# Order of the prologue's tables and casts, the first PSUM bank of each front, and where the mask products are made, in a decoder layer on eight cores

## The chip, the cores and the metric

The kernel runs on the 8 cores of one Trainium2 chip. Each core computes 4 of the 32 sequences and reads and writes nothing of another core; all use the same memory. The time is that of the slowest core in device microseconds. Engines: TensorE (PE in the rows; PEld its weight loads), VectorE (DVE), ScalarE (ACT), GpSimd (POOL), and SyncE (SP), which here only issues DMAs. GpSimd issues DMAs too: all those that cast f32 to bf16, and the staging of keys.

## What is computed

```
ada = silu(c) @ w_ada + b_ada                      # 6 x 1024 per sequence: shift, scale, gate, twice
h = modulate(rmsnorm(x, g_mix), shift_a, scale_a)
gq, gk, gv, gr, gg, mq, mk, mv = split(h @ w_in)   # w_in 1024 x 3088
o_gla  = gla_mixer(...)      # chunked gated linear attention, 4 heads, gated by silu(gr)
o_moba = moba_mixer(...)     # 8 heads; each query sees its own block of 256 keys and the
                             # 3 best of the blocks before; T5 bias; softmax
x = x + gate_a * (concat(o_gla, o_moba) @ w_out)
h = modulate(rmsnorm(x, g_mlp), shift_m, scale_m)
x = x + gate_m * (relu(h @ w_ff1)**2 @ w_ff2)
return rmsnorm(x, g_final)
```

x is 32 x 2048 x 1024 in f32; the MLP is 4096 wide. Matrix products take bf16 operands, those for `ada` and the tables f32.

## The kernel before

**Blocks.** A core works on 16 blocks of 512 tokens (4 sequences of 4). T = n % 4 is a block's place in its sequence. For each block n there is a *front* and then 64 *ticks*. The front has the products K, Q, V with w_in, for n > 0 the output projection of block n-1 (`op`, eight groups), then gr and gv (four groups each, alternating), and `qk` (four groups). In the ticks the block's scores (`sc`), value products (`pv`) and GLA steps run between the MLP products of block n-1 (`f1` in ticks 0 to 31, `f2` in 32 to 63), while x of block n+1 is loaded, normalised (`st`, `rs`, `xs`), transposed by DMA (`xt`) and scaled (`hs`, on the DVE). The scaling for the MLP (`hs` of kind 1) is on ScalarE, ahead of `qk` in the list and so ahead of the first exponentials.

**One list orders everything.** `Plan` writes a list of items. Each engine walks the same list and does its part of each item; SP does too, with weight loads pulled forward to the point where their slot is free. An engine never overtakes in its own order: an instruction that waits holds all behind it.

**PSUM.** Eight banks. In the front they are taken in turn from ring A (4, 5, 6, 0, 1, 2, 3, 7), beginning with the entry that `self.turn["A"]` names. In the ticks the scores use banks 0 and 1, the value sums 2 and 3, GLA 6 and 7, `f1` 4 and 5, `f2` 4 to 7. `begin` waits until the bank's last user has let it go.

**The prologue** (before block 0's front; `Plan.__init__`). w_ada comes in 12 slices of 2 MB. `aw` j loads slice j into one of two buffers, and waits for the product (`am`) of slice j-2; `at` transposes the result. h of block 0 needs slices 0 to 3. `tab` h makes a Toeplitz table of the position bias of head h: a DVE product, two matmuls (line 954), two exponentials, a store to memory. Tables 0 to 3 are made in the prologue, 4 to 7 between the Q groups of block 0. SP's list has the two first slices, x of block 0, tables 0 and 1, slice 2, the four transposes (line 820), slice 3, tables 2 and 3.

**Casts** (GpSimd's queue). w_in has six parts of 512 columns. Three are cast straight into the weight slots (`cast_to_slot`: K's 2064, Q's 1552, V's 2576) and stored from there (`store_slot`); three (`cast_w_in`: 1024 for gr, 512 for gv, 0 for qk) go from memory to memory and are loaded into a slot later by SP (line 844), which waits for the cast. `slices_in(j)` makes GpSimd wait until slices j and j-1 have landed. w_out, w_ff1 and w_ff2 follow, each held back by a later slice or a matmul.

**The mask.** In blocks with T = 2 or 3, the choice of key blocks is added as rows to the query operand `Qa`. One product (`mt`, after the first gr and gv) puts the rows in PSUM. ScalarE makes four 64-partition products from it and the DVE four more, one for each pair of heads; the DVE frees the bank. The first scores wait for both.

## Time and profile before

| | |
|---|---|
| median of 3 runs | 3713.45 us (3711.42 to 4134.0) |
| the profiled execution | 3713.04 us, span 3711.2 us |
| spans of the 8 cores in it | 3699.2 to 3711.2 us |
| mean granted clock of TensorE | 0.974 to 0.976 |
| busy: TensorE, DVE, ScalarE, GpSimd | 93%, 51%, 54%, 12% |
| DMA | 615.25 MB, mean 166 GB/s |

All rows of this document are of core 4, the slowest. A row of the timeline has a start, a duration, the engine, the line of the kernel, what it writes and reads, a count of merged instructions, and in brackets how long the engine was idle before it and what ended that. L991 covers K, Q, qk and f1; L998 covers V, gr and gv; L963 is the product of a slice. A row in us is read from the start of the span.

### The profile page before, as it was taken

The numbers are of one execution on the slowest core, as the hardware profiler recorded it, in microseconds if no ns is written. First come the engines' busy times: TensorE is split into PE (matmuls) and PEld (weight loads), VectorE is DVE, ScalarE is ACT, GpSimd is POOL, SyncE is SP. The second block draws the span as 40 slices with busy tenths as digits, with TensorE's granted clock in tenths as the row PEclk, the third lists the DMA queues.
The fourth block names the chain that finished last, engine by engine and source line by source line (L and its number), as shares of the span: only waits on it lengthen the run. The fifth ranks groups of instructions, "written<-read, shape, count | busy, mean of one in ns | idle before, by whom it ended". The sixth has DMA issues, their size and how long they took to land.

```text
span 3711.2 us, 61811 instructions; the slowest of 8 cores (3699.2 to 3711.2 us)
## 1 busy us (share of the span) xinstructions
PE 3451.0 (93%) x17127; PEld 1600.9 (43%) x17462; DVE 1881.6 (51%) x4003; ACT 2011.2 (54%) x4018; POOL 427.8 (12%) x500
## 2 busy tenths in 40 slices
PE   4848989999999999999999999999999999999988
PEld 2324444444444444444444444444444444444433
DVE  2344455454555555465455446465365546446432
ACT  1435547466563746656563646646554554756531
POOL 1000011021100102021010102111010102102110
PEclk7969999999999999999999999999999999999999
DMA  9998964553546364463556446454454536364343
GB/s 225 212 192 186 185 212 133 176 164 107 193 145 214 127 204 151 140 199 104 164 170 202 151 153 188 138 181 123 134 195 163 196 139 191 128 206 132 106 167 135
DMA packets 240900, 615.25 MB, mean 166 GB/s; under 512 B 150975, under 2 KB 152335, under 8 KB 188852
## 3 DMA queue, kind: packets, MB, share of 16 engines
q1 hardware_dynamic: 222484, 562.95, 47.5%
q0 software_dynamic: 18096, 48.34, 8.0%
q8 instruction: 164, 2.69, 0.3%
q14 instruction: 156, 1.28, 0.1%
HBM read 549.43 MB, written 62.13 MB: 165 GB/s over the span
## 4 chain that ended last, share of the span: by engine, by line
PE 71%; ACT 8%; DMA 7%; issue 6%; DVE 6%; SPq 2%; POOL 1%; ACTq 0%; DVEq 0%; POOLq 0%
PE ps L991 27%; PE ps L1026 22%; PE ps L1148 6%; PE ps L1136 5%; PE ps L998 4%; ACT s_Pt L1340 2%; PE ps L1016 2%; SPq L820 2%; DMA s_R<-x 1%; DMA s_hT<-x 1%; ACT s_arena L1204 1%; DMA wb_in<-w_in 1%; DMA s_x<-w_ada 1%; DMA s_wslot<-wb_in 1%; DMA s_hT<-s_arena 1%
## 5 line engine op out<-in xcount | busy, mean ns | idle before, releaser
L991 PE MATMUL ps<-s_hT,s_wslot 128*128 128x512 bf16 x5481 | 1282.6, 381 | 52.2 <-DVE s_hT L1431 31.1
L1340 ACT ACTIVATE s_Pt<-ps,s_nbias 128x512 bf16<-128x512 f32 (+3 forms) x1280 | 727.1, 620 | 453.6 <-PE ps L1136 431.2
L1026 PE MATMUL ps<-s_wslot,s_arena 128*128 128x512 bf16 x4016 | 925.4, 380 | 4.5 <-issue 0.2
L991 PEld LDWEIGHTS ps<-s_hT,s_wslot 128*128 128x128 bf16 x5632 | 537.1, 98 | 664.9 <-issue 73.5
L1026 PEld LDWEIGHTS ps<-s_wslot,s_arena 128*128 128x128 bf16 x4096 | 399.9, 98 | 467.9 <-issue 5.2
L1632 DVE TENSOR_TENSOR s_arena<-s_arena 128x512 bf16<-128x512 bf16 x512 | 232.6, 455 | 597.5 <-ACT s_arena L1355 590.4
L1355 ACT ACTIVATE s_arena<-ps 128x512 bf16<-128x512 f32 x448 | 265.9, 595 | 357.5 <-PE ps L991 356.7
L1148 PE MATMUL ps<-s_Pt,s_Vint 128*128 128x512 bf16 (+3 forms) x1249 | 339.2, 350 | 26.7 <-DVE s_Pt L1605 11.2
L998 PE MATMUL ps<-s_wslot,s_hT 128*128 128x512 bf16 x1507 | 342.1, 383 | 17.3 <-DMA s_wslot<-wb_in 9.7
L1136 PE MATMUL ps<-s_Qa,s_R 128*128 128x512 bf16 (+3 forms) x888 | 254.4, 357 | 45.3 <-ACT s_Pt L1340 30.8
L763 POOL TENSOR_TENSOR s_x<-s_R,s_rp 128x512 f32<-128x512 f32 x112 | 143.5, 1305 | 1265.1 <-DVE s_rp L1526 1265.1
L1605 DVE TENSOR_TENSOR s_Pt<-s_Pt,s_Mown 128x256 bf16<-128x256 bf16 (+1 forms) x512 | 129.3, 261 | 287.6 <-ACT s_Pt L1340 275.6
L1620 DVE RECIPROCAL s_den<-s_den 128x128 f32<-128x128 f32 x256 | 234.3, 935 | 11.7 <-ACT s_den L1350 9.2
L1204 ACT ACTIVATE s_arena<-s_x 128x1024 bf16<-128x1024 f32 x120 | 126.5, 1054 | 205.6 <-DVE s_x L1645 194.6
L998 PEld LDWEIGHTS ps<-s_wslot,s_hT 128*128 128x128 bf16 x1536 | 149.0, 99 | 204.0 <-issue 33.9
L1016 PE MATMUL ps<-s_wslot,s_attnT 128*128 128x512 bf16 x992 | 226.8, 379 | 2.9 <-issue 1.7
L1148 PEld LDWEIGHTS ps<-s_Pt,s_Vint 128*128 128x128 bf16 x1280 | 123.2, 98 | 156.2 <-issue 53.8
L1643 DVE TENSOR_TENSOR s_rp<-ps,s_gate_m 128x512 f32<-128x512 f32 x128 | 88.5, 691 | 165.7 <-PE ps L1026 160.8
L1136 PEld LDWEIGHTS ps<-s_Qa,s_R 128*128 128x128 bf16 x896 | 87.4, 98 | 173.3 <-issue 81.4
L1016 PEld LDWEIGHTS ps<-s_wslot,s_attnT 128*128 128x128 bf16 x1024 | 95.8, 98 | 121.5 <-issue 12.9
L922 POOL DMA_DIRECT2D s_R<-s_Kt x112 | 61.7, 551 | 731.8 <-PE ps L1136 718.4
L754 POOL TENSOR_TENSOR s_attnT<-s_attnT,s_goutT 128x512 bf16<-128x512 bf16 x60 | 63.0, 1050 | 701.4 <-ACT s_attnT L1330 701.4
(188 smaller groups left out, 3161.2 us busy)
## 6 DMA issues: line engine op xcount, KB each, us to landing
s_wslot<-wb SPq DMA_DIRECT2D x256, 1024.0 KB, 5.1
s_wslot<-wb_in SPq DMA_DIRECT2D x93, 1024.0 KB, 5.6
s_R<-x SPq DMA_DIRECT2D x98, 512.0 KB, 8.3
s_wslot<-wb_out SPq DMA_DIRECT2D x32, 1024.0 KB, 6.8
out<-s_x SPq DMA_DIRECT2D x60, 512.0 KB, 4.1
wb<-w_ff POOLq DMA_DIRECT2D x16, 1024.0 KB, 33.6
s_hT<-x SPq DMA_DIRECT2D x30, 512.0 KB, 8.1
s_R<-s_Kt POOLq DMA_DIRECT2D x224, 64.0 KB, 2.9
```

Of the source, the lines that this page charges most:

```text
L763: e.tensor_tensor(out=xsum(g)[:, tt, ch * 512:(ch + 1) * 512], in0=R[:, tt, ch * 512:(ch + 1) * 512], in1=rp[i % 2][:], op=ALU.add).then_i ...
L991: mm = e.matmul(ps[k][:, :], lhsT=wv(sl)[:, kc, c0:c0 + 128], rhs=hT[w][:, kc, :], start=(kc == 0), stop=(kc == 7))
L998: mm = e.matmul(ps[k][:, :], lhsT=hT[0][:, kc, tt * 128:(tt + 1) * 128], rhs=wv(sl)[:, kc, :], start=(kc == 0), stop=(kc == 7))
L1016: mm = e.matmul(ps[k][:, :], lhsT=attnT[:, kc, tt * 128:(tt + 1) * 128], rhs=wv(sl)[:, kc, :], start=(kc == 0), stop=(kc == 7))
L1026: mm = e.matmul(ps[k][:, :], lhsT=uT[:, fc, tt * 128:(tt + 1) * 128], rhs=wv(sl)[:, fl, :], start=(fc == 0), stop=(fc == 31), skip_group_c ...
L1136: e.matmul(ps[k][:, lo:TB], lhsT=keys, rhs=Qa[par][:, pr, lo:TB], start=True, stop=True).then_inc(full[k], 1)
L1148: e.matmul(ps[ka][:, lo:TB], lhsT=Vint[:, kt, vcol:vcol + 128], rhs=Pt[:, (2 * st + par) % NPT, lo:TB], start=first, stop=last, skip_group ...
L1204: e.activation(out=junk, in_=src, func=AF.Square, scale=1.0 / 32.0, accum_out=ms[w][:, tt:tt + 1]).then_inc(ms_done[w], 1)
L1340: e.activation(out=Pt[:, (2 * st + par) % NPT, lo:TB], in_=ps[k][:, lo:TB], func=AF.Exp, bias=nbias[:, h:h + 1], scale=1.0).then_inc(free[ ...
L1355: e.activation(out=uT[:, fc, :], in_=ps[k][:, :], func=AF.Relu).then_inc(free[k], 1)
L1620: e.reciprocal(out=den[:, q * 128:(q + 1) * 128], in_=den[:, q * 128:(q + 1) * 128]).then_inc(rc_s, 1)
L1632: e.tensor_tensor(out=uT[:, fc, :], in0=uT[:, fc, :], in1=uT[:, fc, :], op=ALU.mult).then_inc(usq, 1)
```

## The change

It has five parts.

1. Prologue: tables 0 and 1 go behind the products of slices 0 and 1 (with j = 1), tables 2 and 3 behind that of slice 2 (j = 2).
2. GpSimd's queue: after the first slot cast, nothing is issued until slices 2 and 3 have landed; then the other two slot casts, and the rest as before.
3. The front takes its banks from entry 4 of ring A (bank 1) for T = 0, n > 0, and from entry 3 (bank 0) for T = 2 and 3; block 0 and T = 1 keep entry 0 (bank 4).
4. The DVE scales h of the next block in tick 59 instead of 60, ahead of the first residual of `f2`'s second half.
5. The mask: ScalarE copies the PSUM rows to `on_` (free at that time) and lets the bank go; GpSimd makes all eight products from there. The first scores wait for GpSimd.

```diff
@@ Plan.__init__
-        self.tab(0)
-        self.tab(1)
...
-            if j == 1:
-                self.tab(2)
-                self.tab(3)
+            if j in (1, 2):
+                self.tab(2 * j - 2)
+                self.tab(2 * j - 1)
@@ Plan.front
-        self.turn["A"] = 0
+        self.turn["A"] = (4 if n else 0, 0, 3, 3)[T]
@@ Plan.ticks
-                if t == 60:
+                if t == 59:
                     add(("hs", n + 1, 0))
@@ gpsimd
             cast_to_slot(0)
...
-            slices_in(1)
+            slices_in(3)
             cast_to_slot(1)
+            cast_to_slot(2)
             store_slot(0)
-            cast_to_slot(2)
-            slices_in(3)
             cast_w_in(1024)
...
+                elif kind == "mt":
+                    g = it[1]
+                    freed(e, ("mt", g))
+                    for pr in range(4):
+                        e.tensor_scalar(out=Qa[0][64:128, pr, :], in0=on_[64:128, :], scalar1=cf[64:128, 332 + 2 * pr:333 + 2 * pr], scalar2=None,
+                                        op0=ALU.mult).then_inc(mt_s, 1)
+                        e.tensor_scalar(out=Qa[1][0:64, pr, :], in0=on_[0:64, :], scalar1=cf[0:64, 333 + 2 * pr:334 + 2 * pr], scalar2=None,
+                                        op0=ALU.mult).then_inc(mt_s, 1)
@@ tensor, the first scores of a block with T >= 2
-                            freed(e, ("mt", g))
+                            e.wait_ge(mt_s, 8 * masked(g) + 8)
@@ scalar, mt
-                    for pr in range(4):
-                        ac = e.activation(out=Qa[0][64:128, pr, :], in_=ps[k][64:128, :], func=AF.Identity, scale=cf[64:128, 332 + 2 * pr:333 + 2 * pr])
-                    ac.then_inc(mt_s, 1)
+                    ready(e, ("btr", 4 * g - 1))
+                    e.activation(out=on_[:], in_=ps[k][:, :], func=AF.Copy).then_inc(free[k], 1)
```

The DVE's `mt` branch, which made the products for `Qa[1]` and freed the bank, is removed.

TensorE's order in the prologue. L954 are tables, L963 the products of slices (8 matmuls each), L970 the transposes of their results, L991 is K of block 0. Before:

```order
L954 MATMUL ps<-s_x 128x384 x2
L954 MATMUL ps<-s_x,s_ts 128x384 x2
L963 MATMUL ps<-s_arena,s_cactT 4x512 x16
L970 MATMUL ps<-s_cf,s_gate_m 128x4 x4
L954 MATMUL ps<-s_x 128x384 x2
L954 MATMUL ps<-s_x,s_ts 128x384 x2
L963 MATMUL ps<-s_arena,s_cactT 4x512 x8
L970 MATMUL ps<-s_cf,s_gate_m 128x4 x4
L963 MATMUL ps<-s_arena,s_cactT 4x512 x8
L970 MATMUL ps<-s_cf,s_gate_m 128x4 x8
L991 MATMUL ps<-s_hT,s_wslot 128x512 x40
```

TensorE there, in the changed kernel (its lines stand some five further down):

```order
L968 MATMUL ps<-s_arena,s_cactT 4x512 x16
L975 MATMUL ps<-s_cf,s_gate_m 128x4 x4
L959 MATMUL ps<-s_x 128x384 x2
L959 MATMUL ps<-s_x,s_ts 128x384 x2
L968 MATMUL ps<-s_arena,s_cactT 4x512 x8
L975 MATMUL ps<-s_cf,s_gate_m 128x4 x4
L959 MATMUL ps<-s_x 128x384 x2
L959 MATMUL ps<-s_x,s_ts 128x384 x2
L968 MATMUL ps<-s_arena,s_cactT 4x512 x8
L975 MATMUL ps<-s_cf,s_gate_m 128x4 x8
L996 MATMUL ps<-s_hT,s_wslot 128x512 x40
```

Each pair of tables has moved behind one more slice: 0 and 1 behind slices 0 and 1, 2 and 3 behind slice 2, with slice 3 last ahead of K. SP's list moves with it: slice 2 now stands right behind x, and all four table stores behind slice 3.

GpSimd's queue in the prologue, from the first slot cast on (L865 a cast into a slot, L875 a store from a slot, L861 a cast from memory to memory). Before:

```order
L865 DMA s_wslot<-w_in 128x2x2048
L878 DMA s_wgg<-w_ing 128x128
L865 DMA s_wslot<-w_in 128x2x2048
L875 DMA wb_in<-s_wslot 128x4096
L865 DMA s_wslot<-w_in 128x2x2048
L861 DMA wb_in<-w_in 256x2048
L875 DMA wb_in<-s_wslot 128x4096
L861 DMA wb_in<-w_in 256x2048
```

GpSimd's queue there, in the changed kernel:

```order
L863 DMA s_wslot<-w_in 128x2x2048
L876 DMA s_wgg<-w_ing 128x128
L863 DMA s_wslot<-w_in 128x2x2048 x2
L873 DMA wb_in<-s_wslot 128x4096
L859 DMA wb_in<-w_in 256x2048
L873 DMA wb_in<-s_wslot 128x4096
L859 DMA wb_in<-w_in 256x2048
```

The order is nearly the same; what moved is the wait: it was for slices 0 and 1 ahead of the second cast and for slices 2 and 3 ahead of the first L861, and is now one wait for slices 2 and 3 ahead of the second cast.

GpSimd in the front of block 2 of the changed kernel, where before the keys' staging (L919, L920) ran on to the next pair's without a product in between (`s_on` is the copy of the mask rows):

```order
L761 TENSOR_TENSOR s_x<-s_R,s_rp 128x512 x6
L913 DMA s_R<-khb 64x2048
L914 DMA s_R<-khb 64x2048
L919 DMA s_R<-s_Kt 64x512
L920 DMA s_R<-s_Kt 64x512
...
L925 TENSOR_SCALAR s_Qa<-s_on,s_cf 64x512
L927 TENSOR_SCALAR s_Qa<-s_on,s_cf 64x512
L925 TENSOR_SCALAR s_Qa<-s_on,s_cf 64x512
L927 TENSOR_SCALAR s_Qa<-s_on,s_cf 64x512
```

The eight products (four of the rows shown, of eight) stand behind the residual sums of block 1 and the six key copies and two block-row copies of block 2.

## Rows read from the trace of the kernel before

**Rows 1.** Chain that ended last, from the page: shares of the span by engine
```profile
PE 71%; ACT 8%; DMA 7%; issue 6%; DVE 6%; SPq 2%; POOL 1%; ACTq 0%; DVEq 0%; POOLq 0%
```

**Rows 2.** The same chain in order of time, first 300 us: start, us, what
```profile
6.73 34.04 DMA s_R<-x
...
66.74 10.53 DMA s_arena<-w_ada
...
78.99 39.03 DMA wb_in<-w_in
118.18 18.35 DMA s_wslot<-wb_in
```

**Rows 3.** Timeline of TensorE, first 160 us
```profile
24.46 2.90 PE L954 MATMUL ps<-s_x 33*128 33x384 f32 x4 [15.17 <-DVE s_x L1394]
...
29.84 9.16 PE L963 MATMUL ps<-s_arena,s_cactT 128*4 128x512 f32 x32
...
59.67 6.17 PE L963 MATMUL ps<-s_arena,s_cactT 128*4 128x512 f32 x16 [8.26 <-DMA s_arena<-w_ada]
...
77.41 5.84 PE L963 MATMUL ps<-s_arena,s_cactT 128*4 128x512 f32 x16 [10.58 <-DMA s_arena<-w_ada]
...
88.53 10.40 PE L991 MATMUL ps<-s_hT,s_wslot 128*128 128x512 bf16 x39 [2.45 <-DVE s_hT L1431]
...
136.66 13.87 PE L998 MATMUL ps<-s_wslot,s_hT 128*128 128x512 bf16 x55 [3.31 <-DMA s_wslot<-wb_in]
```

**Rows 4.** Waits of TensorE over the span: us in total, times, longest
```profile
PE ps L1136 <- ACT s_Pt L1340: 50.0, 72, 12.2
...
PE ps L1136 <- DVE s_qB L1563: 13.1, 9, 1.6
...
PE ps L991 <- DVE s_Qa L1513: 4.3, 8, 0.6
```

**Rows 5.** Timeline of TensorE, end of block 7's front
```profile
1662.34 1.16 PE L1136 MATMUL ps<-s_Qa,s_R 128*128 128x512 bf16 x2 [2.58 <-ACT s_Pt L1340]
```

**Rows 6.** Timeline of ScalarE, end of block 7's front
```profile
1645.53 2.40 ACT L1300 ACTIVATE s_Qa<-ps,s_cf 64x512 bf16<-64x512 f32 x4
...
1655.88 5.75 ACT L1288 ACTIVATE s_hT<-s_hT,s_adaT,s_G2T 128x512 bf16<-128x512 bf16 x8 [2.02 <-DMA s_hT<-s_arena]
1661.53 1.24 ACT L1340 ACTIVATE s_Pt<-ps,s_nbias 128x512 bf16<-128x512 f32 x2
```

**Rows 7.** Timeline of GpSimd there, the last key copy that it issues
```profile
1647.48 0.52 POOL L923 DMA_DIRECT2D s_R<-s_Kt  x1
```

**Rows 8.** Timeline of GpSimd, prologue
```profile
28.15 0.71 POOL L865 DMA_DIRECT2D s_wslot<-w_in  x1 [23.57 <-DMA s_arena<-w_ada]
...
77.86 0.58 POOL L861 DMA_DIRECT2D wb_in<-w_in  x1 [47.74 <-DMA s_arena<-w_ada]
```

**Rows 9.** Timeline of SP's queue, prologue
```profile
35.66 0.33 SPq L795 DMA_DIRECT2D s_arena<-w_ada  x1
43.52 23.12 SPq L820 DMA_TRANSPOSE s_hT<-s_hT  x4
```

**Rows 10.** DMA issues from 0 to 130 us: KB of each, median us to landing
```profile
s_arena<-w_ada SPq DMA_DIRECT2D x4, 2048.0 KB, 20.1
s_wslot<-w_in POOLq DMA_DIRECT2D x3, 1024.0 KB, 22.1
toep<-s_x SPq DMA_DIRECT2D x8, 384.0 KB, 17.5
...
wb_in<-w_in POOLq DMA_DIRECT2D x3, 1024.0 KB, 39.0
```

**Rows 11.** Windows: busy us (count) by engine, granted clock, DMA share, GB/s
```profile
67.00:78.00 11.00, 0.59 (x2) 0.13 (x4) 0.11 (x1) 0.14 (x1) 0.14 (x1) 0.56 0.89 277
```

**Rows 12.** Timeline of TensorE, gr and gv in block 6's front
```profile
1416.44 8.58 PE L998 MATMUL ps<-s_wslot,s_hT 128*128 128x512 bf16 x39
```

**Rows 13.** Groups by line and form, GpSimd: count, busy us, mean ns, idle
```profile
L754 POOL TENSOR_TENSOR s_attnT<-s_attnT,s_goutT 128x512 bf16<-128x512 bf16 x60 | 63.0, 1050 | 701.4 <-ACT s_attnT L1330 701.4
```

More of the change, by code:

```diff
@@ L1506, in _ @@
                                     scalar1=-1.0, scalar2=BIG, op0=ALU.add, op1=ALU.mult).then_inc(gx, 1)
-                elif kind == "mt":
-                    g = it[1]
-                    k = ready(e, ("mt", g))
-                    for pr in range(4):
-                        if pr == 3:
-                            e.wait_ge(mt_s, masked(g) + 1)
-                        ins = e.tensor_scalar(out=Qa[1][0:64, pr, :], in0=ps[k][0:64, :], scalar1=cf[0:64, 333 + 2 * pr:334 + 2 * pr], scalar2=None, op0=ALU.mult)
-                    ins.then_inc(free[k], 1)
                 elif kind == "op":
```

## The prediction, made before the changed kernel ran

> **What bounds the kernel now.** I read the chain of work that ended last first: TensorE holds 71% of it, DMA 7%, and what DMA has lies almost wholly in the first 280 us [rows 1, 2]. So there are two regimes. From block 2 on TensorE hardly stops, and only its own idle time can be won. In the prologue it waits, and the question is which wait ends last.
>
> Then TensorE's timeline of the first 160 us [rows 3]. It starts with the bias tables (waited 15.17 us for the DVE), multiplies adaLN slices 0 and 1 at 29.84, waits 8.26 us for slice 2 and 10.58 us for slice 3, and starts K at 88.53. The next stop is at 136.66: 3.31 us for the weights of gv. The chain shows what is behind that one: a cast of w_in issued at 78.99 that took 39.03 us, and then the slot load that waits for it, 18.35 us [rows 2]. So before that point there are two chains of nearly equal length: the slices (to K, then TensorE work), and the casts on GpSimd's queue. The second ends last, by 3.31 us.
>
> In the fronts I read TensorE's waits by releaser [rows 4]: 4.3 us for the mask products on the DVE and 13.1 us for a bank that the qk evictions still hold, 17.4 us in all, in the eight fronts that have a mask (T = 2 or 3) but for one occurrence. Then one such front engine by engine, that of block 7 [rows 5 to 7].
>
> **Part 1, the slices.** With the tables behind them, the products of slice 0 need not stand behind 5.4 us of table matmuls (24.46 to 29.84). Slices 0 and 1 were both in at 28.15 at the latest [rows 8], and the two products take 9.16 us [rows 3], so slice 0 is multiplied by 28.2 + 4.6 = 32.8 at the latest and slice 2 is asked for then, not at 35.66 [rows 9]. Two casts no longer start at 28.15. They shared the engines with x, whose last tile landed at 40.8 (6.73 + 34.04) [rows 2]. The gain there is bounded by nothing and by the 12.6 us from 28.15 to 40.8 that x had left; I take 5, so x is in at 36. Slice 3, alone in its queue and with GpSimd's queue empty, took 10.53 us [rows 2], so slice 2 behind x is in by about 47 instead of 59.7. From there to the landing of slice 3 the trace has 17.7 us (59.67 to 77.31): the four transposes, which held SP from 43.52 for 23.12 us [rows 9], and 10.53 us. I keep the 17.7: slice 3 lands at about 64 (bounds 61 and 68), some 13 us earlier, and K starts at 75 instead of 88.5. Tables 2 and 3 lie in the wait for slice 3: two times 5.4 us in a gap of some 16.
>
> **Part 2, the casts.** They are released by slice 3: at 64 instead of 77.9. But the list is longer now. I count megabytes of result, a cast twice because it reads f32 (the sizes of the large ones: [rows 10]; a slot is 1 MB). Before, from 77.9 to the slot for gv at 136.5: three casts 6, two stores 2, six table stores 2.25, slice 4 2.0, the final gain's row 0.5, two slot loads 2.0, the first mask tables 0.4. That is 15.15 in 58.6 us, or 258 GB/s. In the changed kernel the gv slot needs, from 64 on: two slot casts 4, the casts of 1024 and 512 4, two stores 2, eight table stores 3.0, slice 4 2.0, the row 0.5, two slot loads 2.0, so 17.5, and a share of the last store and cast (3 MB), which run beside that load; I take 1. At 258 GB/s 18.5 MB take 72 us: the slot is full at 136, where it was at 136.5. With no share it is 132, with all of it 143.5. So TensorE comes to gv about 13 us earlier (120 instead of 133.35) and waits about 16 us there instead of 3.31. The term is -0.5 (bounds -5 and +7), and the bytes, not the order, make it.
>
> A stop of 16 us has a price. After the wait for slice 3 TensorE stood near the lower of its two levels, 1.2 GHz (granted 0.56 of full speed from 67 to 78 [rows 11]), and the first 39 matmuls of K took 10.40 us where 39 of the same size take 8.58 in a steady front [rows 3, 12]. That is +1.8; the lower bound is 0, since behind the 3.31 us stop nothing of the kind was paid.
>
> Behind gv everything is as before: slices 6 to 11 each wait for the product two before, and the x tiles of block 1 for the last GLA matmul of block 0. No term. What comes a few us earlier on DVE and ScalarE in block 0 lies beside TensorE's wait.
>
> **Part 3, the fronts.** The first bank is now 0 (T = 2, 3) or 1 (T = 0), so qk evicts from 3, 7, 4, 5, and the first scores (banks 0, 1) don't wait for it. The mask product's bank comes free after one 0.6 us copy instead of four products. Both waits, 17.4 us, disappear as such. But look at what is late next [rows 5, 6]. In block 7 ScalarE starts the eight scalings of h at 1655.88, when the last transpose lands, and ends at 1661.5; only then come the exponentials of the first scores, at 1661.53, and TensorE's second pair of scores at 1662.34 waited 2.58 us for them. The first f1 product needs the same scalings. Neither is moved: ScalarE was idle before them, so the 1.8 us that it is spared (four products of 2.40 us for one copy [rows 6]) only lengthen its wait for that DMA. TensorE gets there 2 us earlier and waits 2 us longer. I take 0.25 us for each of eight fronts, -2.0; bounds 0 and -17.4. T = 0: one short bank wait moves from the scores to f1; nothing. The scalings of the next h one tick earlier: TensorE never waited for them between block 2 and the end; nothing.
>
> GpSimd's eight products: no row shows one. The nearest is a product of two inputs, 128x512 bf16, 1.05 us [rows 13]; one input may cost half. So 4.2 to 8.4 us; I take 6.4 (0.8 each). GpSimd is free at 1648.0 [rows 7], so they end at 1652 to 1656.4. The scores must be out before 1661.5, so up to 1.6 us each nothing waits. Queued behind them is only the staging of the next pair's keys, which waits for scores anyway.
> The Trainium skill (GPSIMD Engine Reference, 3.1 Elementwise — side-by-side cycle accounting) gives a one-input body about 1.03 cycles an element at 1.2 GHz, an estimate of 0.44 us for 512 elements against 2.6 cycles for two inputs. By that the eight would take 3.5 us and the sum would be the same.
>
> **Sum**, against the profiled execution's own 3713.0 us (span 3711.2 and 1.8 around it; the median of the runs is 3713.45): -0.5 + 1.8 - 2.0 = -0.7, so 3712.
>
> **Rivals.** (A) The casts don't gate: the queue of SP and that of GpSimd together move the same bytes faster once the transposes and the casts lie apart, say at the 277 GB/s of 67 to 78 [rows 11] instead of 258. Then 17.5 to 18.5 MB take 63 to 67 us, gv's slot is full at 127 to 131, and with the slices at 61 at 124: -5 to -12, time 3700 to 3707. For it: the queue of SP alone ran at that rate. Against: the stretch with casts never did.
> The Trainium skill (DMA: Bandwidth & Descriptors, Queues, rings and completion order) says that each DMA engine takes packets from its queues in turn, so an idle GpSimd queue gives SP's all of it; the 10.53 us for slice 3 beside the 24 us for slice 2 agree.
> (B) The front's waits go whole, because the hidden chain is shorter too: -17.4 + 1.3 = 3697. For it: the DVE is spared four products in each. Against: they stood behind the scaled rows that the transposes wait for, not ahead of them.
> (C) Slower: GpSimd's queue, which had casts from 28.15 on [rows 8] and is now idle until 64, can't make up what it didn't move. If two queues together move 235 GB/s, 18.5 MB take 79 us, the slot is full at 143, and a lower clock behind a stop of 23 us adds 2: +8, 3721. It decides from 250 GB/s down.
> (D) Slower by more: GpSimd's product costs over 1.6 us. At 2.5 us each the eight end at 1668, 7 us late, eight times: +56, 3769.
>
> **How the numbers follow.** Forecast (3705 to 3720 by its own bounds) 0.55; A 0.17; B 0.08; C 0.15; D 0.03; other 0.02. The range reaches over A and C and stops short of B and D: 3699 to 3723. A change of over 2% (74 us, about what a measurement of this kernel can tell from no change) is out of reach of all but an extreme D: faster 0.01, within 0.97, slower 0.02.
>
> **What would show it.** Slice 3's product at 61 to 68; K's first matmul at 72 to 79; TensorE's wait at gv grown to 10 to 23 us and its end at 132 to 143; no wait for qB or for the mask product in the fronts, and the wait of the scores for ScalarE up from 50.0 us by about 15; GpSimd's new rows at 0.45 to 1.05 us. I am wrong if gv starts below 130 or above 144, or if the fronts shorten by over 1 us each.

## The result, and the profile after

| | before | changed |
|---|---|---|
| times | 3711.42, 3713.45, 3717.0, 3718.77 us | 3726.75, 3727.14, 3729.53, 3730.41 us |
| ratio | | 1.0036, interval [1.0018, 1.0053] |
| profiled execution | 3713.04 us, span 3711.2 | 3729.53 us, span 3727.6 |
| spans of the 8 cores | 3699.2 to 3711.2, mean 3705.1 | 3713.4 to 3727.6, mean 3718.8 |

(In some executions one die shows a lower granted clock for a while; the times, ratios and means shown leave these out, but the ratios of kernels 2, 6, 7, 9 and 11 below still count one or two in which it was only slightly lower, and kernel 2's is about 1.0035 without its one.) The changed kernel is slower by 0.36%, about 13 us. That is within 2%, as forecast; but 3729.5 us lies above the range, which ended at 3723, and the change was to gain 0.7 us.

The slowest core is a poor measure here: where a core stands at the start of block 2 varies by some 10 us among the cores of one execution, in every kernel. So below I use two means over the eight cores: **the cores' mean**, of their spans (over all undisturbed executions of a set, its error is about 0.5 us, and about 1 us where only five are left), and **the rest**, the span less the start of block 2's K, in the profiled execution (core 4 of before, for instance, 3711.2 - 512.5 = 3198.7). Before: K of block 2 at 508.1, rest 3196.9. Changed: 508.7 and 3210.1. The prologue took and gave nothing that can be told from this scatter; all 13.2 us lie behind the start of block 2.

All rows of the changed kernel are of its slowest core, 3. Lines stand five further down. **The prologue**, TensorE's timeline (answers to [rows 3]):

```profile
21.93 6.04 PE L968 MATMUL ps<-s_arena,s_cactT 128*4 128x512 f32 x16 [11.56 <-DMA s_arena<-w_ada]
...
58.77 6.38 PE L968 MATMUL ps<-s_arena,s_cactT 128*4 128x512 f32 x16
...
69.78 11.19 PE L996 MATMUL ps<-s_hT,s_wslot 128*128 128x512 bf16 x40 [2.06 <-DVE s_hT L1435]
...
136.83 13.55 PE L1003 MATMUL ps<-s_wslot,s_hT 128*128 128x512 bf16 x56 [20.83 <-DMA s_wslot<-wb_in]
```

K starts at 69.78 instead of 88.53, 19 us earlier, and gv at 136.83 instead of 136.66: the stop ahead of it has grown from 3.31 to 20.83 us. SP's queue shows why slice 3 was asked for earlier than forecast (answers to [rows 9]); the four transposes held it for 6.36 us where they had held it for 23.12:

```profile
28.07 0.33 SPq L793 DMA_DIRECT2D s_arena<-w_ada  x1
38.02 6.36 SPq L818 DMA_TRANSPOSE s_hT<-s_hT  x4
44.47 0.54 SPq L793 DMA_DIRECT2D s_arena<-w_ada  x1
```

What stood ahead of slice 3's product is no DMA any more. Slice 3 was asked for at 44.47 and had landed by 54.8, and the product at 58.77 has no wait; ahead of it stand the tables:

```profile
40.46 2.89 PE L959 MATMUL ps<-s_x 33*128 33x384 f32 x4 [6.88 <-DVE s_ts L1398]
43.15 2.76 PE L959 MATMUL ps<-s_x,s_ts 33*128 33x384 f32 x4
45.84 6.03 PE L968 MATMUL ps<-s_arena,s_cactT 128*4 128x512 f32 x16
```

**The fronts**, TensorE's waits over the span: us in total, times, longest (answers to [rows 4]):

```profile
PE ps L1141 <- ACT s_Pt L1344: 40.3, 72, 11.6
PE ps L1141 <- POOL s_Qa L927: 31.4, 8, 4.6
...
PE ps L996 <- DVE s_arena L1564: 5.4, 6, 1.1
```

The 13.1 us for qB and the 4.3 us for the mask's products are gone, as forecast. The wait of the scores for ScalarE, which was to rise from 50.0 by about 15, fell to 40.3. In the place of all these stand eight stops of 3.1 to 4.6 us, 31.4 us in all, for GpSimd's products. GpSimd's groups by line and form say why (answers to [rows 13]); a product of 64x512 took 1.56 us, half as long again as the product of two inputs of twice the size:

```profile
L752 POOL TENSOR_TENSOR s_attnT<-s_attnT,s_goutT 128x512 bf16<-128x512 bf16 x60 | 63.0, 1050 | 701.1 <-ACT s_attnT L1334 701.1
...
L925 POOL TENSOR_SCALAR s_Qa<-s_on,s_cf 64x512 bf16<-64x512 bf16 x32 | 50.0, 1563 | 2.8
L927 POOL TENSOR_SCALAR s_Qa<-s_on,s_cf 64x512 bf16<-64x512 bf16 x32 | 49.8, 1556 | 2.9
```

And then the engine restarts slowly. TensorE's timeline at the end of block 6's front, and windows of it (columns as in [rows 11]: busy us by engine in the order PE, PEld, DVE, ACT, POOL; granted clock; DMA share; GB/s):

```profile
1441.18 1.01 PE L1141 MATMUL ps<-s_Qa,s_R 128*128 128x512 bf16 x2 [3.61 <-POOL s_Qa L927]
1441.99 3.62 PE L996 MATMUL ps<-s_hT,s_wslot 128*128 128x512 bf16 x8
...
1447.41 1.89 PE L996 MATMUL ps<-s_hT,s_wslot 128*128 128x512 bf16 x8
```

```profile
1437.00:1439.00 2.00, 0.57 (x3) 0.08 (x1) 1.99 (x4) 2.00 (x4) 1.91 (x2) 1.00 1.01 418
1439.00:1441.00 2.00, 0.00 (x0) 0.00 (x0) 1.09 (x2) 1.84 (x3) 1.63 (x2) 0.75 1.00 426
1441.00:1443.00 2.00, 1.82 (x5) 0.75 (x6) 0.00 (x0) 1.08 (x2) 0.00 (x0) 0.50 1.00 418
1443.00:1445.00 2.00, 2.00 (x7) 0.61 (x5) 0.00 (x0) 0.18 (x1) 0.00 (x0) 0.50 0.27 115
1445.00:1447.00 2.00, 2.00 (x7) 0.74 (x6) 0.42 (x1) 1.30 (x3) 0.00 (x0) 0.55 0.00 0
1447.00:1450.00 3.00, 3.00 (x21) 1.58 (x20) 0.00 (x0) 2.14 (x5) 0.00 (x0) 1.00 0.00 0
```

During the stop the granted clock falls to 0.50, the lower level of 1.2 GHz, and it stays there for some five us of full work. Eight matmuls take 3.62 us, where eight of the same kind take 1.89 a few us later. In the kernel before the same front stopped twice, and apart (core 4):

```profile
1437.20 0.38 PE L1136 MATMUL ps<-s_Qa,s_R 128*128 128x512 bf16 x1 [1.63 <-DVE s_qB L1563]
1437.54 1.89 PE L991 MATMUL ps<-s_hT,s_wslot 128*128 128x512 bf16 x8
```

```profile
1436.00:1438.00 2.00, 0.80 (x4) 0.41 (x5) 1.99 (x4) 2.00 (x4) 0.00 (x0) 1.00 0.99 393
```

That is a front with T = 2. In those with T = 3 the kernel before meets the lower clock too: in block 7 of core 4 it stops for 1.63 us and then for 2.58 [rows 5], and the eight products of f1 behind take 2.67 us:

```profile
1659.39 0.38 PE L1136 MATMUL ps<-s_Qa,s_R 128*128 128x512 bf16 x1 [1.63 <-DVE s_qB L1563]
...
1664.16 2.67 PE L991 MATMUL ps<-s_hT,s_wslot 128*128 128x512 bf16 x8
```

Counted over the eight cores, in the stretch from 6 us before a front's first scores to 14 us behind them, the clock was at the lower level for a while in 1 of the 32 fronts with T = 2 and in 31 of the 32 with T = 3; in the changed kernel in 29 and in 32. A core spent 19 us at that level in the eight fronts before, and 46 in the changed kernel.

The two parts of the loss can be read from TensorE's busy time behind the start of block 2's K, in the mean over the cores. It grew by 6.5 us, from 3090.2 to 3096.7, for the same products; the time in which TensorE was not busy grew by 6.7 us. Together they are the 13.2 us.

### The profile page after: what moved, and what is told of

It is laid out like the page before. It is cut to its first block, busy times and chain, and to the rows that moved or that the text cites. A ratio compares the mean times of both kernels' runs of the same rounds, so it can differ in the third digit from the quotient of the medians.

```text
span 3727.6 us, 62152 instructions; the slowest of 8 cores (3713.4 to 3727.6 us)
## 1 busy us (share of the span) xinstructions
PE 3485.9 (94%) x17462; PEld 1602.5 (43%) x17462; DVE 1861.7 (50%) x3971; ACT 1997.7 (54%) x3994; POOL 527.5 (14%) x564
## 4 chain that ended last, share of the span: by engine, by line
PE 73%; DMA 7%; ACT 6%; issue 5%; DVE 4%; POOL 4%; SPq 1%; DVEq 0%; ACTq 0%; POOLq 0%
PE ps L996 27%; PE ps L1031 23%; PE ps L1153 6%; PE ps L1141 6%; PE ps L1003 4%; PE ps L1021 3%; ACT s_Pt L1344 2%; DMA s_x<-w_ada 1%; DMA wb_in<-w_in 1%; POOL s_Qa L925 1%; POOL s_Qa L927 1%; DMA s_hT<-x 1%; DMA s_wslot<-wb_in 1%; ACT s_on L1323 1%; DMA s_R<-x 1%
## 5 line engine op out<-in xcount | busy, mean ns | idle before, releaser
L996 PE MATMUL ps<-s_hT,s_wslot 128*128 128x512 bf16 x5632 | 1309.8, 383 | 39.9 <-DVE s_hT L1435 29.5
L1153 PE MATMUL ps<-s_Pt,s_Vint 128*128 128x512 bf16 (+3 forms) x1280 | 346.6, 351 | 23.4 <-DVE s_Pt L1601 11.5
L1141 PE MATMUL ps<-s_Qa,s_R 128*128 128x512 bf16 (+3 forms) x896 | 259.8, 363 | 53.3 <-POOL s_Qa L927 31.4
L919 POOL DMA_DIRECT2D s_R<-s_Kt x112 | 62.2, 555 | 646.1 <-PE ps L1141 632.7
L1021 PEld LDWEIGHTS ps<-s_wslot,s_attnT 128*128 128x128 bf16 x1024 | 95.7, 98 | 121.5 <-issue 12.9
```

The source lines that it names most:

```text
L996: mm = e.matmul(ps[k][:, :], lhsT=wv(sl)[:, kc, c0:c0 + 128], rhs=hT[w][:, kc, :], start=(kc == 0), stop=(kc == 7))
L1021: mm = e.matmul(ps[k][:, :], lhsT=attnT[:, kc, tt * 128:(tt + 1) * 128], rhs=wv(sl)[:, kc, :], start=(kc == 0), stop=(kc == 7))
L1141: e.matmul(ps[k][:, lo:TB], lhsT=keys, rhs=Qa[par][:, pr, lo:TB], start=True, stop=True).then_inc(full[k], 1)
L1153: e.matmul(ps[ka][:, lo:TB], lhsT=Vint[:, kt, vcol:vcol + 128], rhs=Pt[:, (2 * st + par) % NPT, lo:TB], start=first, stop=last, skip_group ...
```

## The experiments

"Masks" is part 5 of the change, "bank" part 3; "filler" are matmuls that nobody reads. TensorE's waits are those from 515 to 3700 us, mean over the cores: 88.6 before, 95.7 in the changed kernel. The cores' mean is given less that of the kernel before, run beside it on the same chip.

| kernel | ratio, interval | cores' mean | rest | waits |
|---|---|---|---|---|
| before | 1 | 0 | 3196.9 | 88.6 |
| changed | 1.0036 [1.0018, 1.0053] | +13.7 (profiled ones) | 3210.1 | 95.7 |
| 1 changed, masks undone | 1.0016 [1.0006, 1.0026] | +5.7 | 3202.2 | 94.4 |
| 2 before + masks | 1.0046 [1.0019, 1.0073] | +13.0 | 3207.2 | 95.5 |
| 3 before + bank, tick 59 | 1.0012 [1.0002, 1.0022] | +4.9 | 3201.6 | 94.2 |
| 4 changed, products on the DVE | 1.0018 [1.0007, 1.003] | +7.8 | 3203.5 | 92.4 |
| 5 before, another bank | 1.0005 [0.9995, 1.0014] | +1.8 | 3196.6 | 86.0 |
| 6 the same + filler | 1.0022 [0.9994, 1.0051] | +3.7 | 3200.1 | 81.2 |
| 7 kernel 3 + filler | 1.0008 [0.9997, 1.0019] | +0.5 | 3196.4 | 77.2 |
| 8 changed + filler | 1.0016 [1.0005, 1.0026] | +4.9 | 3200.8 | 73.2 |
| 9 before + prologue | 1.0001 [0.9981, 1.002] | +0.2 | 3201.6 | 88.0 |
| 10 kernel 1, one more cast ahead | 1.0009 [0.9998, 1.0019] | +4.9 | 3201.6 | 94.3 |
| 11 changed, products shared | 1.0036 [1.0, 1.0071] | +1.7 | 3198.6 | 90.8 |
| 12 changed, two forms | one execution | -1.8 | 3193.2 | 85.6 |
| 13 changed, two-input products | 0.9991 [0.9976, 1.0006] | -4.1 | 3192.2 | 85.6 |
| 14 the same, another bank | 0.9997 [0.9987, 1.0008] | -3.2 | 3193.6 | 85.7 |

### Which part: kernels 1, 2 and 3

Kernel 1 is the changed kernel with part 5 undone in all four engines; kernel 2 is the kernel before with part 5 alone; kernel 3 the kernel before with

```diff
-        self.turn["A"] = 0
+        self.turn["A"] = (4 if n else 0, 0, 3, 3)[T]
...
-                if t == 60:
+                if t == 59:
```

> The changed kernel with the mask products made as before (four on ScalarE and four on the DVE from PSUM, nothing on GpSimd); prologue, first bank and tick 59 as changed. Theory 1 (the eight GpSimd products gate the first scores): TensorE's 31.4 us of waits for GpSimd go, and what it cost over before, some 13 us, goes with them: ratio to before 0.999 to 1.000 (-3 to 0 us). Theory 2 (the other parts, the prologue above all, cost the 13 us and the wait for GpSimd only hides another wait that ends just before it): ratio 1.002 to 1.004. Within theory 1: if ScalarE's scalings of h hold the first exponentials whatever TensorE does, the waits of the first scores for ScalarE come back and the gain over before is under 3 us; if not, the 17.4 us of bank and mask waits go whole and the ratio is 0.995 to 0.996.

> The kernel before with only the mask part changed (one ScalarE copy, eight products on GpSimd). Theory 1: GpSimd's products take 1.56 us each as in the changed kernel and end after TensorE is ready for the first scores in all eight fronts with a mask; +12 to +15 us, ratio 1.003 to 1.004. Theory 2: ratio 0.999 to 1.001.

> The kernel before with only the front's first bank and the scaling in tick 59 changed. Hidden chain (ScalarE's scalings bind): the waits for qB (13.1 us) are gone and those for ScalarE's exponentials are longer by about as much; -3 to 0 us. If the chain does not bind: -10 to -13 us, ratio 0.9965 to 0.9973.

The masks alone cost 13 us by the cores' mean (10.3 by the rest), and GpSimd's wait is there in full without the rest of the change. Undoing them in the changed kernel (kernel 1) gives back 7.9 us of its rest and leaves the 5 of the bank, so neither of the two theories of kernel 1 held alone. On core 0 of kernel 2

```profile
PE ps L1144 <- POOL s_Qa L930: 31.6, 8, 4.6
```

The bank with tick 59 does not give 2 us, it costs 5. On core 4, where 13.1 us of waiting for qB stood before [rows 4], it now has:

```profile
PE ps L1136 <- ACT s_Pt L1340: 55.8, 80, 12.7
...
PE ps L991 <- DVE s_arena L1568: 14.0, 9, 2.8
```

With the first bank at 0, qk evicts from banks 3, 7, 4 and 5, and f1's first product takes bank 4, which `qk.2` holds until the DVE has evicted it. So the wait for the bank has not gone: it has moved from the second scores to f1, and there it falls together with the wait for ScalarE, in one stop of 2.85 us where the kernel before had 1.63 and 0.20. Behind that the clock falls here as well (kernel 3, core 4, block 6):

```profile
1436.83 3.07 PE L991 MATMUL ps<-s_hT,s_wslot 128*128 128x512 bf16 x8 [2.85 <-ACT s_hT L1288]
```

```profile
1438.00:1440.00 2.00, 2.00 (x6) 0.75 (x5) 0.00 (x0) 0.63 (x2) 0.00 (x0) 0.50 0.33 139
```

Not always: with T = 2 this was so in 13 of 32 fronts over the eight cores, and with T = 3 in 30 of 32, one less than in the kernel before. And it is not what the bank costs. Behind the start of block 2's K TensorE's busy time is 0.6 us less than in the kernel before; its waits are 5.7 us longer, 0.5 of that outside the fronts (more than 12 us from their first scores). The loss of kernel 3 is in longer waits in the fronts. Tick 59 was not tried by itself, but it stands outside them.

### Is the bank's wait on the path, and what does the clock cost: kernels 5 to 8

Kernel 5 takes the bank's wait away altogether, from the kernel before; kernels 6, 7 and 8 put matmuls whose result nobody reads where TensorE would stop (all that is asked for is still computed):

```diff
-        self.turn["A"] = 0
+        self.turn["A"] = (0, 0, 1, 1)[T]
```

```diff
                         e.matmul(ps[k][:, lo:TB], lhsT=keys, rhs=Qa[par][:, pr, lo:TB], start=True, stop=True).then_inc(full[k], 1)
+                    if pr == 0 and kt == 0 and T >= 2:
+                        k = begin(e, ("acc", g, 0, 0))
+                        for _i in range(10):
+                            e.matmul(ps[k][:, :], lhsT=Kt[:, 0, 0:128], rhs=hT[0][:, _i % 8, :], start=True, stop=True, skip_group_check=True)
```

In kernel 8 there are 14 of them, ahead of the wait for GpSimd.

> The kernel before, whose fronts with a mask begin at entry 1 of the ring (bank 5): qk then evicts from 1, 2, 3, 7, and neither the first scores nor the first f1 product (bank 4) waits for the last evictions. Nothing else is changed. Bank theory (moving the first bank costs 5 us because f1 then waits for qk's third eviction): no such wait here, so -2 to -5 us against before. Clock theory (what costs is one long stop of TensorE in place of several short ones: in the banks-alone kernel its granted clock fell to 0.50 for some 4 us behind a stop of 2.85 us, where before it stayed at 1.00 with stops of 0.64, 1.63 and 0.20): the waits merge in front of the f1 product, which waits for ScalarE's scalings anyway; the first f1 product takes 3 us instead of 1.9, and the time is +2 to +6 us though less is waited for.

> The same, with ten matmuls of 128x128 by 128x512 (2.2 us at full clock) behind the first scores of each block with a mask, into the bank of the first value sum, which nobody reads until that sum begins it anew. They compute nothing that is used. Clock theory: TensorE does not stop for long, its clock stays at 1.00, the first f1 product takes 1.9 us, and this kernel is 3 to 8 us faster than the one without them, and not slower than before. Bank theory, or no effect of the clock: the added work is at best hidden, 0 to +17 us against the one without.

> The kernel with only the banks and tick 59 changed (ratio 1.0012 to before), plus the same ten matmuls behind the first scores of each block with a mask. Clock theory: 3 to 6 us less than without them, equal to before within 2 us. Without an effect of the clock: no gain, up to +17 us.

> The changed kernel, plus fourteen such matmuls (3.0 us) ahead of the wait for GpSimd's products, in a stop that is 3.1 to 4.6 us long. Clock theory: the stop itself stays (GpSimd ends when it ends), but the 1.7 us that the first f1 product loses and as much around it come back: 12 to 20 us less than the changed kernel, near before. If only GpSimd's time matters: the same as the changed kernel within 2 us.

Kernel 5 is what the prediction said of the bank's wait, seen clean: 13 us of it went, and ScalarE's share of the waits rose from 27.3 to 34.4 us. The rest stayed the same to 0.3 us. What went was hidden behind ScalarE's scalings of h: all waits together fell by only 2.6 us, and TensorE was busy 2.1 us longer. Neither the gain nor the loss that was expected of it came.

In kernel 8 the products behind the stop ran at full clock (core 4, block 6):

```profile
1436.06 3.19 PE L1134 MATMUL ps<-s_hT,s_Kt 128*128 128x512 bf16 x14
1439.84 0.59 PE L1144 MATMUL ps<-s_Qa,s_R 128*128 128x512 bf16 x2 [0.59 <-POOL s_Qa L927]
1440.31 1.89 PE L996 MATMUL ps<-s_hT,s_wslot 128*128 128x512 bf16 x8
```

GpSimd is as late as before, and 9.3 us of the 13.2 are back, for 14 matmuls that compute nothing. The lower clock is gone from all 32 fronts with T = 2, and from 10 of the 32 with T = 3; a core spends 9 us at that level in its fronts, where it was 46 in the changed kernel and 19 in the kernel before. So the filler recovers losses that the kernel before has too, and the 9.3 are not all the change's; 12 to 20 had been expected. Kernel 7 gets back 5.2 us in the same way. Kernel 6, from which 3 to 8 us less were expected and which took 3.5 more by the rest, decides nothing: its filler waited for the eviction of `qk.1` itself, 11.5 us, and made a stop of its own.

### Who makes the products: kernels 4 and 11

> The changed kernel with its eight products moved from GpSimd to the DVE, still read from the bf16 copy that ScalarE makes. The DVE scales 128x512 bf16 from SBUF in 0.33 us, so eight should take about 2.7 us, as its four from PSUM did before, and ScalarE keeps the 1.8 us that it is spared. Theory 1: within 2 us of the kernel with the products back (ratio to before 0.998 to 1.000). A fast front would also show whether it was GpSimd as such or the number of products: if eight products cost on any engine, this one is slow too (1.002 and more).

> The changed kernel with the eight products shared: the four of Qa[0] on GpSimd, the four of Qa[1] on VectorE (0.35 us each, the duration of the VectorE row of the kernel with all eight there), both from the bf16 copy. GpSimd's chain behind the copy falls from 12.5 to 6.2 us. My theory, that the number of GpSimd's products times 1.56 us makes the stop that ends with L927: the wait for GpSimd vanishes, the wait for ScalarE's L1344 comes back to 34 us per core, the second wait, for block f+1's bank (L1564), grows to 14 us, and behind block 2's K the time is that of the kernels without GpSimd's products, about 3202 to 3204 us against 3210.1 of the changed kernel; ratio to the kernel before 1.0012 to 1.0020. Rival, that GpSimd's products cost by their mere presence (its port, its priority), not by their number: the ratio stays at 1.003 to 1.0036 or falls by half at most, to 3206 or more behind block 2's K. Second rival, that the gate moves with no second wait behind it: the ratio is 1.0000 or less.

Kernel 4 has all eight on the DVE, from ScalarE's copy (0.35 us each); kernel 11 four there, four on GpSimd. With four, GpSimd's wait has vanished, though each product still took 1.61 us: it is the length of the chain, not the presence of GpSimd's work, that made the stop. The table's ratio for kernel 11 counts two executions at 3757 us and is not to be used; its cores' mean is +1.7 and its rest 3198.6, less than the 3202 to 3204 that I expected. Kernel 4, expected within 2 us of kernel 1 and at most at the time of the kernel before, is 7.8 us above it, so eight products on the DVE are no way out: f1's wait for the bank that the DVE evicts comes to 14.4 us a core there, against 5.4 in the changed kernel.

### Why 1.56 us, and what is left without it: kernels 12 to 14

```diff
-                        e.tensor_scalar(out=Qa[0][64:128, pr, :], in0=on_[64:128, :], scalar1=cf[64:128, 332 + 2 * pr:333 + 2 * pr], scalar2=None,
-                                        op0=ALU.mult).then_inc(mt_s, 1)
+                        e.tensor_tensor(out=Qa[0][64:128, pr, :], in0=on_[64:128, :], in1=A(cf, 64 * 340 + 332 + 2 * pr, [[340, 64], [0, 512]]),
+                                        op=ALU.mult).then_inc(mt_s, 1)
```

and the same for `Qa[1]`: the column of cf is read 512 times as a second input. Kernel 13 has this in all eight, kernel 14 also the bank of kernel 5 for T >= 2; kernel 12 has it in four and a constant scalar of 1.0 in the others (so it leaves the factor of `Qa[0]` out, and its results are not the reference's).

> The changed kernel with two other forms of GpSimd's products: the four of Qa[0] with a constant scalar (1.0) in place of a column of cf, the four of Qa[1] as a product of two tensors, on_ by a column of cf repeated 512 times. The masks' numbers of Qa[0] are therefore not the reference's (the factor is left out). It asks why a product of 64x512 takes 1.56 us where the subtraction of 128x512 takes 1.05 us. If the column as scalar is what costs: the constant form takes about 0.8 us and the product of two tensors 1.0 to 1.6. If the width (bf16 in and out, 64 rows) sets it: both forms take 1.5 us or more. If one input is slower than two by this engine's own body: the constant form stays at 1.56 and the two-tensor form takes about 1.05 us.

> The changed kernel with one thing different: all eight of GpSimd's products are products of two tensors (the copy by a column of cf repeated along the row), so that nothing of the computation is left out. Such a product took 1.03 us in the kernel with two forms, so the chain behind the copy is 8.3 us against 12.5. My theory, that the length of GpSimd's chain made the loss (the stop that ends with L927, and the lower granted clock behind it): the stop shrinks from 3.9 us to nothing or to the 0.3 us at which ScalarE's chain lets go, the granted clock behind it stays at 1.00 in most fronts, behind block 2's K the time is 3190 to 3198 us against 3210.1, and the ratio to the kernel before lies between 0.997 and 1.0005. Rival, that the one look at the two forms was a lucky execution, or that the first bank's new place costs by itself: the ratio stays at 1.001 or more, 3200 us or more behind block 2's K.

> The same, and the first product bank for T >= 2 turned to 1 in place of 3, so that the next block's first product does not wait for qk.2's bank (that wait was 5.3 us over the six fronts with T >= 2 that show it). If that wait still lies on the path once GpSimd is short: 3 to 5 us less than the kernel with the two-input products alone, and this is the best of all. If, as in the kernel before with the same turn, a bank's wait only hands its time to ScalarE's: the same time within 1.5 us behind block 2's K.

Groups by line and form, kernel 12:

```profile
L925 POOL TENSOR_SCALAR s_Qa<-s_on 64x512 bf16<-64x512 bf16 x32 | 47.6, 1487 | 2.7
L927 POOL TENSOR_TENSOR s_Qa<-s_on,s_cf 64x512 bf16<-64x512 bf16 x32 | 33.0, 1032 | 2.6
```

The same product, on the same engine, in the same place, takes 1.03 us as a product of two tensors and 1.49 to 1.56 as a product with a scalar, whether that is a column or a constant. With 1.03 for all eight (kernel 13), the chain is 8.3 us and no longer the last: its wait is gone from TensorE's list (it had been 31.3 us), and on core 3 block 6's front is

```profile
1426.40 0.59 PE L1141 MATMUL ps<-s_Qa,s_R 128*128 128x512 bf16 x2
1428.76 1.89 PE L996 MATMUL ps<-s_hT,s_wslot 128*128 128x512 bf16 x8 [1.76 <-ACT s_hT L1293]
```

```profile
1428.00:1430.00 2.00, 1.25 (x6) 0.68 (x7) 1.59 (x3) 2.00 (x4) 0.00 (x0) 1.00 0.98 315
```

One stop of 1.76 us, clock at 1.00. The rest falls by 17.9 us to 3192.2. That one form is the whole loss: in the same kernel, nothing else changed, it turns 13.7 us above the kernel before into 4.1 below it, by the cores' mean (five undisturbed executions against eleven); by the slowest core kernel 13 and the kernel before can't be told apart (0.9991, and the interval holds 1). The lower clock is back where the kernel before has it, in 2 fronts with T = 2 and in all 32 with T = 3. The bank of kernel 5 adds nothing to it (kernel 14, 1.4 us more in the rest, 0.9 in the mean): once GpSimd is short, bank 0 costs nothing either. The DVE, spared its four products, seems to get to `qk.2` earlier (f1's wait for that bank: 6.8 us a core in kernel 13, 13.6 in kernel 1).

Kernel 12 shows one thing more. Its eight products take 1.26 us in the mean, and TensorE waited 11.6 us a core for them, 1.45 in each front. Yet its waits in all are those of kernel 13 (85.6) and its rest is only 1.0 us more. A wait for GpSimd of that length stands in the place of ScalarE's; what costs comes between 1.26 and 1.56 us a product.

### The prologue: kernels 9 and 10

Kernel 9 is the kernel before with parts 1 and 2 alone. Kernel 10 is kernel 1 with one cast of w_out, 2 MB read, put ahead of the cast that gv needs:

```diff
             store_slot(1)
+            e.dma_start(out=wb_out.ap()[0], in_=w_out_d.ap()[0], max_dma_last_dim=8192).then_inc(cast_out[0], 16)
             cast_w_in(512)
...
-            for i in range(2):
+            for i in range(1, 2):
```

> The kernel before with the prologue's edits alone (the tables one slice later, casts 1 and 2 behind slice 3); fronts, banks and masks as before. My theory, that the casts' bytes set gv's start and that everything ahead of it only moves into that wait: block 0's K starts some 19 us earlier, at 70 us instead of 88.5, gv starts within 1 us of the kernel before on the same core on average, block 2's K within 1 us on average, and the time is 3712 to 3720, the ratio between 0.9990 and 1.0010. Rival, that the prologue carries a part of the 13 us: the ratio is 1.0015 or more, and block 2's K starts some 5 us later.

> The changed prologue with the first cast of w_out put ahead of GpSimd's cast of w_in's columns from 512 (the masks back on ScalarE and VectorE, so that the kernel beside it is the changed one with the masks' part undone). Nothing else in front of gv moves. My theory, that gv waits for the casts' bytes in their order: gv starts later by the time of one more cast ahead of its slot, some 8 to 14 us (145 to 151 us instead of 137 on average), with the stop ahead of it longer by as much. Rival, that the slot waits for its turn on SP or for buffers, not for the casts: gv stays within 2 us of 137. What it costs in all: up to the same 8 to 14 us if nothing behind gv gives it back, so a ratio of up to 1.005.

Kernel 9 has the cores' mean of the kernel before (+0.2). In its profiled execution cores 0 to 3 had a clock of 0.967 to 0.969, which makes the rest of 3201.6; on cores 4 to 7 (0.973 to 0.975) it is 3196.0. Block 0's K came 17 us earlier on average (66.9 against 83.8), gv at the same time (134.5), and block 2's K at 510.8, 2.7 us later, where within 1 us had been expected.

Kernel 10 answers two questions. gv starts at 143.9 on average, against 134.6 in kernel 1: 9.3 us for one cast, so it is the casts' bytes that gate. But block 2's K starts at 509.1 against 508.9, and the time is not longer (+4.9 against +5.7), where up to 8 to 14 us more had been thought possible. The 9 us are given back behind gv, in TensorE's waits for the slices. Core 0 of kernel 1, and then of kernel 10:

```profile
137.97 14.44 PE L995 MATMUL ps<-s_wslot,s_hT 128*128 128x512 bf16 x56 [17.66 <-DMA s_wslot<-wb_in]
191.43 3.58 PE L960 MATMUL ps<-s_arena,s_cactT 128*4 128x256 f32 x16 [7.90 <-DMA s_R<-w_ada]
212.22 6.23 PE L960 MATMUL ps<-s_x,s_cactT 128*4 128x256 f32 x32 [5.99 <-DMA s_x<-w_ada]
```

```profile
144.26 13.97 PE L996 MATMUL ps<-s_wslot,s_hT 128*128 128x512 bf16 x56 [27.23 <-DMA s_wslot<-wb_in]
192.65 3.31 PE L961 MATMUL ps<-s_arena,s_cactT 128*4 128x256 f32 x16 [3.33 <-DMA s_R<-w_ada]
209.44 5.18 PE L961 MATMUL ps<-s_x,s_cactT 128*4 128x256 f32 x32 [2.36 <-DMA s_x<-w_ada]
```

The first stop grew by 9.6 us; the two behind it shrank by 4.6 and by 3.6.

## Why the prediction was wrong

**GpSimd's products: the step that failed.** The prediction took 0.8 us each, from the nearest row (two inputs, 1.05 us) as an upper bound and the thought that one input may cost half. They took 1.56, and one input is the slower form. The point of decision, "up to 1.6 us each nothing waits", was wrong too: the chain was set against 1661.5, when the first exponentials of the scores run; but the scores themselves, and the f1 products queued behind them on TensorE, stand ahead of that, and eight products of 1.56 us with their gaps end 3.1 to 4.6 us after TensorE gets there. Block 6 shows both: the products began at 1427.6, ended at 1440.7, and TensorE had stopped since 1437.57. So rival D's mechanism came, and sooner than at the 1.6 us that it named. The wait for GpSimd begins at about 1.1 us a product (TensorE waited 3.9 us in the mean, 0.5 for each product of 1.56, and for eight of 1.03 it does not wait), and it costs from somewhere above 1.26 us on (kernel 12). The sum had nothing for this term. It is worth +8 us beside the new bank (3210.1 less 3202.2), +10 alone.

**The front's banks: -2.0, and the runs show +5.** That the waits for qB are hidden by ScalarE was right (kernel 5: the rest unchanged when they go). But the prediction followed only the scores' banks, and took f1's first product to need nothing but the scalings. It needs bank 4, which the new turn gives to `qk.2`. TensorE's waits there became 5.7 us longer (kernel 3), and that is the whole of it.

**The clock.** The prediction gave the stop ahead of gv a price of +1.8, and held that behind the stop of 3.31 us in the kernel before nothing of the kind was paid. It was:

```profile
136.66:139.00 2.34, 2.33 (x6) 0.85 (x7) 0.00 (x0) 0.00 (x0) 0.00 (x0) 0.50 1.20 220
```

There the clock was at the lower level too, and 55 products took 13.87 us; in the changed kernel, behind 20.83 us, 56 took 13.55. So this term is nothing. The price came where none was put, in the fronts, whose eight stops of 3.9 us on each core are followed by the lower clock in 61 of 64 cases, against 32 of 64 fronts before; with it goes the busy time that is 6.5 us longer, half of the loss.

**Part 1** was right in direction: slice 3's product was to start at 61 to 68 and did at 58.77, K at 72 to 79 and did at 69.78. Both are 2.2 us ahead of the range. The prediction kept the transposes' 23.12 us as a fixed piece, and they took 6.36. It is not shown what of their surroundings made that, as casts and table stores had both gone from beside them. It also laid the tables into the wait for slice 3. There is no such wait: slice 3 had been in for 4 us when TensorE came through with the tables, which had waited 6.88 us for the DVE.

**Part 2** was right in its numbers: gv between 132 and 143.5, measured 136.83 (134.7 on average over the cores, 134.5 before), its stop between 10 and 23, measured 20.83; the bytes make it (kernel 10). What failed is the step behind it, "behind gv everything is as before", with the prices of rivals A and C: a gv later by 9 us cost nothing at the start of block 2, since the slices behind gate next. A would have brought nothing, nor would C have cost its 8 us.

**The two sides** of the forecast, then: the prologue, on which most of the working went, is neutral to about 1 us (it was to cost 1.3); the loss is in the part that had the least, an operation for which no row stood, bounded from above by a row that is no bound.

## What to carry to other kernels

An operation that no row shows is not bounded by a row of another form on the same engine, even one of twice the size with one input more: leave its upper end open, find the point from which it decides, and give that case a chance of its own. When work is moved to an idle engine, its whole chain is to be set against the moment at which the waiting engine arrives, not against the next thing that it hides behind; and try another form of the instruction before giving the move up. A bank that is turned away from one user lands on another: follow every user of the ring. And a stop can cost more than its length: look at the granted clock behind it, in the kernel before too, and count the busy time of the same products beside the waits.

## What the runs showed of the hardware

GpSimd makes 64x512 bf16 by a column in 1.56 us, by a constant in 1.49, and as a product of two tensors (one of them f32, read with a step of 0) in 1.03; a 128x512 product of two tensors takes 1.05, so the number of partitions hardly counts between these two (their second inputs differ). The DVE makes the product by a column in 0.35.
The Trainium skill (GPSIMD Engine Reference, 3.1 Elementwise — side-by-side cycle accounting) has about 2.6 cycles an element for `tensor_tensor`, an estimate of 1.11 us for 512 elements at 1.2 GHz, and the 1.03 to 1.05 us are 5 to 7% below it; its 1.03 cycles for a one-input body, from which the prediction's estimate of 0.44 us came, do not fit: the form with one tensor and a column took 1.56 us, and the measurement decides.

TensorE's granted clock fell to 0.50 in stops of 3.6 and 2.85 us and stayed there for two to five us after the work was back, while stops of 1.76 and 1.63 us in the same place (block 6) left it at 1.00. Where a stop of 1.63 us was followed by one of 2.58 (block 7 of the kernel before), it fell as well. Matmuls that nobody reads, in the stop, kept it up in 42 of 64 fronts and won 9.3 us of 3727.

Four DMA transposes held SP's queue for 23.12 us with casts and table stores beside them and for 6.36 us without.
